# Reporting TensorE's page turns from its sequencer, ahead of the page's end

## The edit

Each turn is reported by a semaphore increment that is an instruction of its own in TensorE's program, ahead of a product, instead of by a product's completion. Its place is the first product that starts within 32 instructions of the page's end, instead of the first one that ends at or behind 8 instructions past the boundary and carries no other signal. The count of instructions takes the new ones in.

```diff
-TURN_MARKS = (8,)
+TURN_MARK = -32
 TURNS_AHEAD = 3
...
 def page_turns():
 
-    def place(n):
-        return n // len(TURN_MARKS) * PAGE + TURN_MARKS[n % len(TURN_MARKS)]
-
     at, turns, free_at, used_at = FIRST_IN_PAGE - WAITS["g0"], set(), [], []
-    passed = sum(m < FIRST_IN_PAGE for m in TURN_MARKS)
     for e in range(N_EXP):
         for owner, name, waits, first, calls, size, signal_every in pe_order(e):
             at += WAITS.get(waits, 0)
             for i in range(first, first + calls):
+                if at >= (1 + len(turns)) * PAGE + TURN_MARK:
+                    turns.add((owner, name, i))
+                    at += 1
                 at += size
...
-                if at >= place(passed + len(turns)) and not has_signal:
-                    turns.add((owner, name, i))
...
-            def turned(ins, e, block, call):
+            def turn(e, block, call):
                 if (e, block, call) in PAGE_TURNS:
-                    ins.then_inc(page_turn, 1)
+                    pe.sem_inc(page_turn, 1)
...
                             for lo in (0, P // 2):
+                                turn(e, f"{kind}{c}", call)
                                 ins = mm(o[lo:lo + P // 2, :], pairs[:, m % 2, lo:lo + P // 2],
                                          xgT[e % 2][:, k, :], start=(k == 0 and m % 4 == 0), stop=(k == KD - 1),
                                          skip_group_check=True)
-                                turned(ins, e, f"{kind}{c}", call)
                                 call += 1
```

More of the change, by code:

```diff
@@ L1092, in gather @@
                         for n in range(3):
+                            turn(e, "gather", call)
                             ins = gather_part(j, k, t, n, t == 0 and n == 0, t == 1 and n == 2)
-                            turned(ins, e, "gather", call)
                             call += 1
@@ L1102, in onehot_transposes @@
                 for t in range(TT):
+                    turn(e, "oh", t)
                     ins = mm(bank(6)[0:SLOTS, t * P:(t + 1) * P], onehot[e % 2][:, t, :], ident_bf, start=True, stop=True)
-                    turned(ins, e, "oh", t)
                 ins.then_inc(ohT_ps, 1)
@@ L1156, in m_down @@
                             for lo in (0, P // 2):
+                                turn(e, f"d{c}", call)
                                 ins = mm(o[lo:lo + P // 2, :], d[:, i, m * P + lo:m * P + lo + P // 2],
@@ L1159, in m_down @@
                                          skip_group_check=True)
-                                turned(ins, e, f"d{c}", call)
                                 call += 1
@@ L1170, in y_transposes @@
                 for m in range(KD):
+                    turn(e, "y", m)
                     ins = nc.tensor.transpose(bank(6 + m // 4)[0:SLOTS, m % 4 * P:(m % 4 + 1) * P], yT[:, m, :], ident)
-                    turned(ins, e, "y", m)
                 ins.then_inc(yT_ps, 1)
@@ L1189, in scatter_piece @@
                 for n, lo in enumerate((0, P // 2)):
+                    turn(e, "s", 2 * i + n)
                     ins = mm(bank(6 + hf)[lo:lo + P // 2, quarter * 256:(quarter + 1) * 256],
@@ L1193, in scatter_piece @@
                              start=(quarter == 0), stop=True, skip_group_check=True)
-                    turned(ins, e, "s", 2 * i + n)
                 if quarter:
```

## What the kernel has to compute

```python
def swiglu(x, w_gate, w_up, w_down):
    return (jax.nn.silu(x @ w_gate) * (x @ w_up)) @ w_down

def moe_swiglu(h, router_w, w_gate, w_up, w_down):
    xt = h.reshape(B * T, D)
    top_val, top_idx = lax.top_k((xt @ router_w).astype(jnp.float32), TOP_K)
    gates = jax.nn.softmax(top_val, axis=-1)
    combine = jnp.einsum("nk,nke->ne", gates, jax.nn.one_hot(top_idx, N_EXPERTS, dtype=jnp.float32))
    y = jnp.zeros((B * T, D), dtype=jnp.float32)
    for e in range(N_EXPERTS):
        y = y + combine[:, e:e + 1] * swiglu(xt, w_gate[e], w_up[e], w_down[e]).astype(jnp.float32)
    return y.reshape(B, T, D).astype(h.dtype)
```

## The kernel as it stood

| what | value |
|---|---|
| time, median of 3 runs | 1592.11 us (1589.5 to 1596.15) |
| span of the profiled execution | 1591.7 us |
| PE busy, instructions | 1517.8 us (95%), 25973 |
| PE weight loads busy | 1330.8 us (84%) |
| share of the chain of work that ended last: PE, issue | 92%, 3% |
| lines of the expert products in that chain: L1133, L1157 | 35%, 18% |
| queue q1 (weights): packets, MB, share of 16 engines' span | 132384, 427.70, 71.9% |
| queue q8 (instructions): packets, MB, share | 204, 3.34, 0.8% |
| an expert unit from issue to landing, median by group | 7.7 to 8.5 us |
| SyncE's wait ahead of a unit for L1133 and L1157, from 600 us on | 507.5 us and 239.2 us |

### Its profile

How to read it: one execution, slowest core, us unless ns; L and a number is a source line. 1 busy time by engine, 2 the same in 40 slices (tenths; PEclk the granted TensorE clock), 3 DMA queues, 4 the chain that set the end, 5 groups by cost and what they waited for, 6 DMA issues and landing times.

```text
span 1591.7 us, 54543 instructions
## 1 busy us (share of the span) xinstructions
PE 1517.8 (95%) x25973; PEld 1330.8 (84%) x25973; DVE 256.7 (16%) x489; ACT 179.0 (11%) x383; POOL 143.6 (9%) x167
## 2 busy tenths in 40 slices
PE   8999999999999999999999999999999999999997
PEld 7787587777687865989999999899999999998996
DVE  3433310000143435000010010010000000000102
ACT  3233120000131322100000000000000000000001
POOL 2243200000022532200000000000000000000000
PEclk9999999999999999999999999999999999999999
DMA  9213244444242245999999999999999999999992
GB/s 335 89 53 133 106 159 159 159 159 146 92 161 106 76 154 229 360 377 376 363 374 376 357 348 376 356 382 369 365 376 366 370 367 369 367 355 373 389 379 88
DMA packets 133612, 433.48 MB, mean 272 GB/s; under 512 B 9082, under 2 KB 33916, under 8 KB 119052
## 3 DMA queue, kind: packets, MB, share of 16 engines
q1 hardware_dynamic: 132384, 427.70, 71.9%
q0 software_dynamic: 672, 2.14, 0.4%
q10 hardware_dynamic: 332, 0.13, 0.0%
HBM read 428.89 MB, written 1.05 MB: 270 GB/s over the span
## 4 chain that ended last, share of the span: by engine, by line
PE 92%; issue 3%; DVE 2%; ACT 1%; POOL 1%; DMA 0%; ACTq 0%; DVEq 0%
PE ps L1133 35%; PE ps L1157 18%; PE ps L982 9%; PE ps L681 8%; PE ps L993 4%; PE ps L844 4%; PE ps L692 3%; PE ps L1190 2%; PE ps L1062 1%; PE ps L801 1%; PE ps L714 1%; PE ps L677 1%; PE ps L811 1%; PE ps L707 1%; PE ps L821 1%
## 5 line engine op out<-in xcount | busy, mean ns | idle before, releaser
L1157 PE MATMUL ps<-LT_sb,ring 128*64 128x88 f32 x5376 | 218.4, 239 | 16.2 <-issue 15.1
L1157 PEld LDWEIGHTS ps<-LT_sb,ring 128*64 128x64 f32 x5376 | 212.0, 137 | 21.7 <-issue 19.4
L1133 PE MATMUL ps<-wpost,ring 128*64 128x88 f32 x5376 | 217.0, 240 | 12.4 <-issue 10.9
L1133 PE MATMUL ps<-AT_sb,ring 128*64 128x88 f32 x5376 | 217.0, 239 | 9.9 <-issue 9.7
L1133 PEld LDWEIGHTS ps<-wpost,ring 128*64 128x64 f32 x5376 | 210.9, 138 | 17.5 <-issue 15.4
L1133 PEld LDWEIGHTS ps<-AT_sb,ring 128*64 128x64 f32 x5376 | 211.7, 138 | 14.6 <-issue 13.9
L982 PEld LDWEIGHTS ps<-hT_sb,ring 128*128 128x128 f32 x768 | 136.0, 190 | 24.6 <-issue 9.1
L982 PE MATMUL ps<-hT_sb,ring 128*128 128x256 f32 (+1 forms) x768 | 155.7, 362 | 0.0
L681 PE MATMUL ps<-hT_sb,ring 128*128 128x256 f32 x576 | 128.2, 380 | 0.0
L681 PEld LDWEIGHTS ps<-hT_sb,ring 128*128 128x128 f32 x576 | 108.1, 190 | 15.0 <-issue 0.5
L1985 POOL TENSOR_SCALAR small<-small 128x1 f32<-128x1 f32 x16 | 3.9, 241 | 1203.3 <-ACT late L1513 933.6
(11 more groups left out here) (284 smaller groups left out, 1156.5 us busy)
## 6 DMA issues: line engine op xcount, KB each, us to landing
ring<-in_moe_w_gate SPq DMA_DIRECT2D x84, 1024.0 KB, 8.4
ring<-in_moe_w_up SPq DMA_DIRECT2D x84, 1024.0 KB, 8.0
ring<-in_moe_w_down SPq DMA_DIRECT2D x84, 1024.0 KB, 8.2
late<-in_moe_w_up SPq DMA_DIRECT2D x28, 1024.0 KB, 8.5
late<-in_moe_w_gate SPq DMA_DIRECT2D x28, 1024.0 KB, 7.7
late<-in_moe_w_down SPq DMA_DIRECT2D x28, 1024.0 KB, 8.0
ring<-in_ffn_w_gate SPq DMA_DIRECT2D x11, 1024.0 KB, 5.4
ring<-in_ffn_w_up SPq DMA_DIRECT2D x11, 1024.0 KB, 8.1
```

What stands on the lines that cost most here:

```text
L1133: ins = mm(o[lo:lo + P // 2, :], pairs[:, m % 2, lo:lo + P // 2], xgT[e % 2][:, k, :], start=(k == 0 and m % 4 == 0), stop=(k == KD - 1), ...
L1157: ins = mm(o[lo:lo + P // 2, :], d[:, i, m * P + lo:m * P + lo + P // 2], moe_hid[:, 2 * j + i, :], start=(first and m % 4 == 0), stop=las ...
```

## Timing with the edit

Slower: a run takes 7.2% more time than it did.

The changed kernel took 1705.28 us (median of 5 runs, 1699.77 to 1715.91) against 1592.88 us for the kernel before, a ratio of 1.0718 with a 95% interval of 1.0687 to 1.0750. The forecast was 1583 us, faster; the change made the kernel slower by 7%.

A forecast was written before the change was run, and what follows sets the result against it. The prediction took the expert stage to be bound by instruction gaps at page turns and nearly full transfer engines. About half of the free 2 to 3% back gave 1592 - 9 = 1583 us, 8 times in 10 between 1562 and 1620 us.

The forecast's parts named there:

- TensorE stops at page turns: Expert stage: stops at turns of 256-instruction pages, next 16 KB packet late among weight packets; 43.4 us in 64 gaps.
- the stage sits near two limits: Expert stage: transfer engines 96 to 98% busy; without gaps weights flow only 2 to 3% faster, 14 to 22 us.
- the report comes 0.9 us earlier or somewhat more: Each page turn: reported about 40 instructions earlier, 0.9 us, and more because the sequencer need not await a product's end.
- follow the page's fetch closely: SyncE at page turns: its two weight transfers start sooner, so that they come closely behind the page's fetch.
- the transfer queue would run dry less often: Expert-stage weight transfers: about half of the free 2 to 3% back, some gaps gone, 1592 - 9 = 1583 us.
- The way to the other side: Transfers get ahead of the instruction packet: 174 turns wait 0.3 us more, 52 us, 1644 us; slower by over 0.5%: 0.32.

## Review

### Why the prediction was wrong

The main cause: with each page turn reported 32 instructions ahead of the page's end, SyncE issues its two weight transfers of 1 MB (units) 1.35 us ahead of the end of a page's products, and so of the page boundary, instead of 0.45 us behind it, and the packet with TensorE's next 256 instructions has to wait for them. It started 3.65 us behind a page's start instead of 2.73 us, pages grew from 5.43 to 6.13 us, and 174 pages make 122 us. With the same sequencer increments put back to 8 instructions behind the boundary the kernel took 1591.2 us, beside 1589.14 us for the kernel before; with the product's increment moved to 32 instructions ahead it took 1712.59 us. The place did it, not the kind of report. With half of each transfer left out, at the changed kernel's place, it took 1557.77 us in one run: it is the weight bytes that the packet waits for.

- **That TensorE stops at page turns, for instructions late among weights, and not for weights: right.** The gaps stand multiples of 256 instructions apart, and TensorE went on 1.4 us (median) behind the end of the packet of 16 KB with its next page, in both kernels. Halving the weight bytes of the changed kernel left 15.7 of its 139.7 us of gaps.
- **That the stage sits near two limits, with 2 to 3% free on the transfer engines: right for the kernel before, but no bound on a loss.** Their share was 0.97 to 0.98 and fell to 0.88 to 0.89. The 720 us that the 2 to 3% were taken of stand in no row; the expert stage lasts 939.0 us, which would make the free part 19 to 28 us instead of 14 to 22. A limit on the gain says nothing about the other side.
- **That the report comes 0.9 us earlier or somewhat more: half of the shift.** The units start 1.8 us earlier. The 40 instructions between the old place and the new are 0.8 to 0.9 us of it. The trace has the increment's event, at 32 ahead in the program, when the array starts the instruction about 68 ahead of the page's end; a sequencer that is 36 instructions in front is another 0.7 us. The old report came 0.39 us behind a boundary, as the product had to end.
- **That the weight transfers, started sooner, would "follow the page's fetch closely": the step that failed, and the direction with it.** They went in front, and the page's packet started 3.65 us behind the page's start instead of 2.73 us. I had assumed that 0.9 us moves the issue up to the fetch, not past it, and had not laid the issue times in SyncE's timeline beside the page boundaries. The old issue stood 0.45 us behind the boundary, so a shift of 1.8 us took it well past. How far ahead is too far was not measured finely: with the increments 8 instructions behind the boundary, 64 of 148 pages had their transfers start 0.42 us ahead of the page's first product, and the packet still came after 2.21 us.
- **That the transfer queue would run dry less often, for a gain of 9 us: wrong in consequence.** Weights are released by page turns, so slower pages release fewer; the rate went from 367 to 370 GB/s to 322 to 327 GB/s.
- **The way to the other side that I named, transfers ahead of the instruction packet at 0.3 us a page turn, ending at 1644 us: the right mechanism, at less than half its size.** It was 0.70 us a turn. 0.61 MB more weights stood waiting at the boundary, 1.7 us of the engines' time at 370 GB/s.

### What to carry to other kernels

Where a kernel streams weights at the full rate of the transfer engines and its engine's program is long, the instruction packets wait in the same traffic: look for "issue" gaps that stand multiples of a page's instructions apart, and lay the packet's start beside the issue times of the bulk transfers. Two bulk transfers of 1 MB held back until 0.45 us behind the page turn left gaps of 0.30 us a page here, in the mean; started 1.35 us ahead of it they made 0.92 us, and the page 0.70 us longer. A sequencer that reports from behind the boundary cannot report before it has crossed it; a report from ahead of it gets further ahead whenever the next page is late (in the changed kernel the transfers started 1.3 us ahead of a page that was on time, and 2.5 us ahead of a late one, medians). For a change in the time of an issue, ask first which other transfer it overtakes; the bound on the gain does not bound the loss.

### What the runs showed of the hardware

- An instruction packet of 16 KB took about 1.0 us from start to end, and TensorE went on about 1.4 us after that (1.38 to 1.42 us median in all six kernels). The Trainium skill, Advanced Engine Details and Errata, ISA Cache, gives a line of 16 KB for 256 instructions; the trace agrees, with gaps multiples of 256 instructions apart and 3.34 MB in 204 packets.
- The packet comes one page ahead and no more: where it started over 3 us behind a page's start, the next boundary of the changed kernel had a gap of 1.11 us in the mean, and otherwise of 0.03 us. The Trainium skill, Runtime: NRT & Kernel Launch, Instruction fetch mechanics, has the sequencer fetch the next page while it runs the current one, which the trace bears out, and calls the cost of a page's end mostly hidden, which this stage does not: 64 gaps and 43.4 us before, 122 gaps and 139.7 us after, in the rows of the expert products.
- The order by time of issue is not strict. Before the change 0.06 MB of the weights issued ahead of a boundary had yet to start when the packet with the next instructions did, after it 0.35 MB. Which of the 16 engines carried the packet is not in the records, and so it stays open whether it waits for all that is ahead of it or is let in between two units.
- Page turns reported half a page ahead are better than those an eighth of a page ahead (1628.85 against 1705.28 us), and 8 instructions behind the boundary is best of the places tried (1591.2 us from the sequencer, 1589.14 us from the product). No place between 8 and 128 instructions behind the boundary was run, nor one between 32 ahead of it and 8 behind it.
